# The sixteen small gate products put among the first two key tiles

## The edit

The first half of the gate products stands in the loop over the chunks of the first two tiles, ahead of chunk 2; the second half, with its signal `abg_t`, ahead of chunk 6. Nothing stands between the two tiles and tile 2 any more. The products, their operands, their bank and their order are the same.

```diff
                 for k in range(KD):
+                    if k == 2:
+                        window_gates(0)
+                    if k == 6:
+                        window_gates(1).then_inc(abg_t, 1)
                     pe.wait_ge(x_lo, 2 * k + 2)
                     for n in range(2):
                         window_step(n, k)
...
             first_tiles()
-            window_gates(0)
-            window_gates(1).then_inc(abg_t, 1)
             window_tile(2)
```

## The computation

```python
proj = x @ w_in
qkv, z, a, b, q_n, kv6, g_n, gate_a, gate_b = jnp.split(proj, split_pts, axis=-1)
qkv = jax.nn.silu(causal_dwconv(qkv, conv_w))
...
g = -jnp.exp(a_log) * jax.nn.softplus(a + dt_bias)
beta = jax.nn.sigmoid(b)
...
gates = jax.nn.sigmoid(g_n)        # of the sparse attention
```

## The kernel as it stood

| | |
|---|---|
| time, median of 3 runs | 343.98 us (332.5 to 356.6) |
| the profiled execution's own time | 334.07 us |
| its span on the slowest core; the 8 cores | 332.4 us; 326.5 to 332.4 us |
| granted clock of TensorE, core by core | 0.975 to 0.999 |
| busy: TensorE, VectorE, ScalarE, GpSimd | 317.6, 150.3, 110.1, 35.1 us |
| the chain that ended last, by engine | TensorE 86%, VectorE 5%, ScalarE 4%, DMA 3% |
| `abg_w`: queued at, landed after | 1.72 us, 10.2 us later |
| ScalarE begins the split of chunks 2, 4, 6 (parts 1, 2, 3 of x landed) | 11.31, 13.97, 16.88 us |
| ScalarE splits tile 2's weights; VectorE the rest of them | 19.31 for 1.06 us; 20.40 for 1.22 us |

### One profiled run, no edit

The page is one execution under the profiler, slowest core; times in us unless marked ns, Lnnn a source line. Parts: engine busy times, 40 slices in busy tenths (PEclk is TensorE's granted clock), DMA queues, the critical chain, the costliest instruction groups (busy, mean ns, idle before and its releaser), DMA issues.

```text
span 332.4 us, 4719 instructions; the slowest of 8 cores (326.5 to 332.4 us)
## 1 busy us (share of the span) xinstructions
PE 317.6 (96%) x1955; PEld 192.7 (58%) x1955; DVE 150.3 (45%) x328; ACT 110.1 (33%) x208; POOL 35.1 (11%) x25
## 2 busy tenths in 40 slices
PE   8789999999899999999989999999999999999995
PEld 6658765765576665678869534246784533334332
DVE  0638999697948975355685324020130300002003
ACT  2545337647417431367441311033403210004101
POOL 0004423232343040000000000000000000000000
PEclk9999999999799999999999999699999989999998
DMA  7999960747607849799999999999909999999980
GB/s 167 310 245 337 368 240 20 262 135 252 237 2 258 331 171 302 254 335 323 328 337 353 322 343 340 353 343 338 344 21 314 305 333 321 346 339 347 343 356 32
DMA packets 13637, 91.48 MB, mean 275 GB/s; under 512 B 1520, under 2 KB 2032, under 8 KB 3888
## 3 DMA queue, kind: packets, MB, share of 16 engines
q1 hardware_dynamic: 13392, 89.87, 80.1%
q0 software_dynamic: 224, 1.31, 1.2%
HBM read 90.91 MB, written 0.26 MB: 274 GB/s over the span
## 4 chain that ended last, share of the span: by engine, by line
PE 86%; DVE 5%; ACT 4%; DMA 3%; issue 1%; DVEq 0%; SPq 0%; ACTq 0%
PE banks L535 15%; PE banks L1038 9%; PE banks L509 8%; PE banks L510 8%; PE banks L511 8%; PE banks L1058 6%; PE banks L1043 3%; DMA xraw<-first 3%; PE banks L990 2%; PE banks L974 2%; PE banks L1020 2%; PE banks L575 1%; PE banks L928 1%; PE banks L639 1%; PE banks L745 1%
## 5 line engine op out<-in xcount | busy, mean ns | idle before, releaser
L509 PE MATMUL banks<-xh,wlo 128*128 128x512 f32 x112 | 45.6, 407 | 3.1 <-DVE wlo L1365 2.0
L510 PE MATMUL banks<-xl,whi 128*128 128x512 f32 x112 | 44.4, 397 | 0.0
L511 PE MATMUL banks<-xh,whi 128*128 128x512 f32 x112 | 44.2, 395 | 0.0
L456 POOL TENSOR_TENSOR wlo<-slot,whi 128x1024 fp32r<-128x1024 f32 x11 | 26.7, 2427 | 54.2 <-ACT whi L1077 54.2
L1038 PE MATMUL banks<-slot,xnT 128*64 128x512 f32 x128 | 29.9, 611 | 0.0
L509 PEld LDWEIGHTS banks<-xh,wlo 128*128 128x128 f32 x112 | 21.3, 190 | 9.8 <-DVE wlo L1365 3.0
L1396 DVE SCALAR_TENSOR_TENSOR kvT<-pads,cst,kvT 128x512 f32<-128x512 f32 x24 | 24.0, 1001 | 0.9
L511 PEld LDWEIGHTS banks<-xh,whi 128*128 128x128 f32 x112 | 21.4, 192 | 4.7
L510 PEld LDWEIGHTS banks<-xl,whi 128*128 128x128 f32 x112 | 21.5, 192 | 4.1
L535 PE MATMUL banks<-slot,xo 128*64 128x512 f32 x96 | 23.0, 604 | 0.0
L1751 DVE BATCH_NORM_STATS2 small<-banks 128x6 f32<-128x512 f32 x3 | 2.1, 699 | 43.2 <-PE banks L535 22.4
(11 more groups left out here) (337 smaller groups left out, 499.5 us busy)
## 6 DMA issues: line engine op xcount, KB each, us to landing
slot<-stream SPq DMA_DIRECT2D x48, 1024.0 KB, 11.2
slot<-ffn_main SPq DMA_DIRECT2D x16, 1024.0 KB, 15.0
slot<-ffn_down SPq DMA_DIRECT2D x11, 1024.0 KB, 26.6
slot<-ffn_rest SPq DMA_DIRECT2D x8, 768.0 KB, 14.4
xraw<-first SPq DMA_DIRECT2D x4, 768.0 KB, 10.9
mN<-memN POOLq DMA_DIRECT2D x1, 1024.0 KB, 11.8
cst<-table SPq DMA_DIRECT2D x1, 975.0 KB, 20.2
posi<-pos SPq DMA_DIRECT2D x1, 256.0 KB, 17.2
```

The costliest lines, as they stand in the source:

```text
L456: pool.tensor_tensor(wlo[:, n % 2, :], slots[at][:, (n % 2) * KD * P:(n % 2 + 1) * KD * P], whi[:, n % 2, :].bitcast(F32), ALU.subtract).t ...
L509: mm(ps, lo[:, c], xh[:, k, :], start=k == 0, stop=False)
L510: mm(ps, hi[:, c], xl[:, k, :], start=False, stop=False)
L511: last = mm(ps, hi[:, c], xh[:, k, :], start=False, stop=k == KD - 1)
```

## Timing with the edit

Run time stayed within half a per cent, down by 0.39%.

The change takes 0.4% off: the ratio of the times to those of before is 0.9961, with a 95% interval of 0.9946 to 0.9976. On 333.7 us (the middle of the runs of before that the ratio uses) that is 1.3 us, between 0.8 and 1.8. The change moves eight products and not sixteen: `window_gates` issues four a half, and the trace shows each float32 product as two records.

The account below looks back on a forecast made before the run. TensorE was taken to bound the kernel end to end, busy 317.6 of 332.4 us. Holes of 0.7 and 1.1 us gave 1.8, of which 1.5 was kept: 331.8 us, from 334.07 profiled and 332.5 lowest; range 328.5 to 343.5.

Parts of the forecast that it names:

- 0.7 us come from the first hole: Ahead of chunk 2, TensorE idles 0.73 us until VectorE has split it; the first half of the gate products fills this.
- 1.1 us from the second, because the zeroing waits for the last gate product: Ahead of tile 2, TensorE idles 1.13 us for ScalarE's copy of tile 0, held by the zeroing of pads; this goes.
- Tile 2 starts near 22.8 us and not at 24.64: At tile 2's start on TensorE, both holes together were to give 1.8 us, all on the path.
- 1.5 us are left at the end: At the kernel's end, most of the 1.8 us won by tile 2 was to remain: 1.5 us, 0.5%.
- the discount: From 1.8 us at tile 2 to 1.5 at the end: TensorE's 1.3 us wait at the decay sums may grow a little.
- The strongest rival, gate weights that land 2 us late: Ahead of chunk 2, TensorE would wait for late gate weights, delaying everything behind: about 335 us; no separate chance given.
- Chunk 2 is pushed back by about 0.2 us: In tile 0, the first half's 0.96 us exceeds the 0.73 us hole, so chunk 2 starts about 0.2 us later.

## Review

### Why the prediction was right in its mechanism and wrong in its base

The main cause of the measured 1.3 us is that the first half of the gate products now lies in gaps in which TensorE had been idle for chunks of x, and that the last of them no longer holds up the zeroing and the copy ahead of tile 2. Counted from a core's first product to tile 2, this stretch went from 15.71 to 14.05 us, 1.66 us less, mean of 8 cores. With the first half alone moved ahead of chunk 2 it was 14.93 us; with both halves ahead of chunk 6 it was 14.68 us: gains of 0.78 and 1.03 us, each from its own gap. From the span's start tile 2 came 1.44 us earlier, at 22.84 us and not at 24.28.

- **"0.7 us come from the first hole": right in kind, read from one core.** The core in the trace idled 0.73 us ahead of chunk 2. Over the 8 cores it was 0 to 0.79 us there, with up to 1.2 us more ahead of chunks 4 and 6 where x came late. The half of the products placed early absorbs later gaps too, since it lets the splits get ahead: idle time among the chunks went from 0.79 to 0.04 us on average.
- **"1.1 us from the second, because the zeroing waits for the last gate product": right, and shown.** With the whole change in place and only the zeroing tied to the end of tile 1, 1.21 us of idle time came back ahead of tile 2 and the stretch grew to 15.20 us, though no gate product stood there. The zeroing must wait for those products because `pads` lies where they still read `xraw`; with them moved forward it ended 1.3 us before it was needed on the slowest core. On two other cores 0.79 and 0.47 us of the hole stayed, since tile 2's weights landed late and VectorE zeroes only behind their split.
- **"Tile 2 starts near 22.8 us and not at 24.64", 1.8 us earlier: close, 1.6 on the core read.** The forecast is for one core, whose tile 2 came 15.37 us after its first product; after the change 13.73 us passed there, and tile 2 came at 22.93. Two terms were short: a half of the gate products was taken for 0.96 us and put 1.09 more between products (1.32 us from the one ahead to the one behind, less the ordinary 0.23), and tile 2 still stands 0.26 us behind ScalarE's copy. That the mean of the 8 cores came at 22.84 us is partly luck, since their mean before was 24.28 and not 24.64.
- **"1.5 us are left at the end": right in size, 1.3 (0.8 to 1.8).** The reason given for the discount did not show: TensorE's wait at the decay sums stayed at 1.3 us, and the time from tile 2 to the first of them went from 55.67 to 55.79 us. Four extra products put in behind tile 2, 1.7 us of work, arrived undiminished there on all 8 cores, and at the end on the one pair of cores that could be compared. What lies between the 1.44 or 1.66 us at tile 2 and 1.3 at the end is within the interval. Waits for the last feed-forward weights averaged 0.84 us before and 1.07 after, 0 to 2.3 from core to core in both, and the slowest core had none before and 2.0 us after, so that a give-back of 0.2 us there is possible and not shown.
- **The strongest rival, gate weights that land 2 us late: it did not happen.** They landed 8.4 to 10.4 us after their queueing at 1.7 us. From a core's first product to its first gate product all 8 cores took 2.94 to 3.05 us, so none was held up. On two cores (landings of 9.7 and 10.4 us) the landing ended a pause of 0.4 us in TensorE's weight loads, but a pause of that length stands ahead of the gate products on the other cores as well. The margin was small, and what 2 us more would cost stays untested.
- **"Chunk 2 is pushed back by about 0.2 us": right for the core read, too little where x lands early.** Counted from the first product, chunk 2 came at 3.79 us on the core of the forecast; after the change it came at 3.94 to 4.05 us on all, 0.15 later than there but 0.47 later than the mean of before, 3.52. On the slowest core VectorE had chunk 2's split done at 12.78 us (12.36 + 0.42), and its first product came at 13.48, behind the gate products, 0.7 us later. By the Trainium skill (PSUM — Partial Sum Buffer, section Engine vs sequencer instructions) matmuls start and complete in program order, and the trace agrees: what was ready stood behind what was issued first. It cost less than it looks, as the gaps ahead of chunks 4 and 6 closed.
- **The step that failed is the last: the time counted from.** The forecast of 331.8 us took 1.5 us off a base between the profiled 334.07 and the lowest run, 332.5, and left unsaid how that stands to the median of 343.98 us given as the time before. Read against that median it promises 12.2 us, eight times its own sum, and no row of the profile holds that. That median was of three runs that spread by 7%; 21 runs give 334.53 us before and 332.55 after. Read against 334.53 us the forecast still promises 2.7 us, where the ratio gives 1.3. The runs that the ratio uses have their middles at 333.7 and 332.2 us; the base of 333.3 us (1.5 more than the forecast) and the forecast of 331.8 both lie 0.4 us below them, so that the forecast came near the time by a base that happened to suit. The range up to 343.5 us was as wide as it was for the same reason. With a spread of 7% between three runs, the forecast had to be given as a difference, -1.5 us or a ratio of 0.9955, with its base named.

### What to carry to other kernels

Before moving work off a seam, look at what the work's last instruction releases: here 1.92 us of products cost 1.92 us plus a chain of zeroing and copy behind them, and moving them forward took the chain off the path as well, until the next condition (there, the landing of tile 2's weights) set the time. An engine's early gaps while inputs land are room for products whose inputs are already there, and a gap filled early also absorbed later ones here; but the order is fixed, so the filler's own input must be in by then. Where one trace gives the gap, read the same gap on all cores, and compare such small changes by starts inside the kernel and not by the ends alone.

### What the runs showed of the hardware

At one place in the kernel the granted clock fell on some cores and not on others, and the slowest core is one on which it fell. Busy time of each engine, granted clock, DMA share and GB/s in two stretches: core 6 and core 1 of before, and core 5 of after.

```profile
core 6: us, PE busy (x) PEld busy (x) DVE busy (x) ACT busy (x) POOL busy (x), PEclk, DMA share, GB/s
80.00:85.00 5.00, 3.67 (x13) 1.03 (x11) 4.65 (x15) 3.98 (x7) 2.09 (x1) 1.00 0.59 180
85.00:90.00 5.00, 4.48 (x12) 3.43 (x13) 4.90 (x12) 2.23 (x6) 2.55 (x4) 0.67 0.75 243
```

```profile
core 1: us, PE busy (x) PEld busy (x) DVE busy (x) ACT busy (x) POOL busy (x), PEclk, DMA share, GB/s
80.00:85.00 5.00, 3.68 (x15) 1.03 (x11) 4.33 (x14) 4.03 (x7) 2.35 (x1) 1.00 0.59 203
85.00:90.00 5.00, 4.46 (x18) 3.29 (x18) 4.90 (x14) 2.50 (x7) 2.55 (x4) 1.00 0.81 277
```

```profile
core 5: us, PE busy (x) PEld busy (x) DVE busy (x) ACT busy (x) POOL busy (x), PEclk, DMA share, GB/s
80.00:85.00 5.00, 3.65 (x13) 1.36 (x14) 4.90 (x18) 3.45 (x9) 1.67 (x3) 1.00 0.71 228
85.00:90.00 5.00, 5.00 (x17) 3.92 (x16) 4.26 (x8) 1.41 (x4) 1.60 (x3) 0.66 0.58 192
```

TensorE had been busy about 3.7 of the 5 us before on all three, around its waits at the decay sums, and then the clock fell on two of them, for part of the stretch, from the level of 2.4 GHz to that of 1.2, and not on the third. The Trainium skill (TensorE: Matmul & The Clock Gate, section What's actually happening) gives these two as the levels to be seen, and a mean of 0.67 over 5 us agrees with a fall during part of it. The stretch from the last decay sum to the first products of the keys with themselves took 7.6 us on core 6 and 6.0 on core 1, so one fall costs 1.6 us, as much as the whole change brings. Four of 8 cores fell there before (7.6 us; spans 330.7 to 332.4 us, the others 6.0 us and 326.5 to 327.4), and four of 8 after (spans 328.1 to 330.5 us, three of the others 324.9 to 325.3 and one 329.3): the change did not touch it, but it buries a gain of this size in a comparison of single executions.

The lengths of records do not add up to a cost: four products of zeros with 256 columns left eight records of 0.38 us, 3.0 us in sum, and cost 1.7 us in the stream. The Trainium skill (Trainium Kernel Development and Optimization, section Performance Expectations) warns that matmul busy time is a bad metric for how close a kernel is to its roofline, because matmuls are pipelined; the overlapping records agree.
